# Mixture-of-experts stage: down's rests all on VectorE, the first round's lists and rests reordered, table loads moved

## The chip, the cores and the metric

One core of one Trainium2 chip runs the kernel. The metric is the device time of one launch in microseconds (us). The kernel before takes 1263.15 us, the median of three runs (1261.19, 1263.15 and 1263.32).

## What is computed

The kernel is one decoder layer: token mixing (a gated recurrence and dilated attention), then a hierarchical mixture of experts over 1056 token rows, each followed by a layer norm. The change lies in the second half. Cut to what matters, the reference is:

```python
def hier_moe(u, ...):
    g_logits = u @ w_router_group + b_router_group
    g_idx = top_k(g_logits, 1)
    e_logits = (u @ w_router_expert + b_router_expert)[group g_idx]
    top_v, top_i = top_k(e_logits, 2)
    comb = one_hot(expert_id) * softmax(top_v) * p_group
    for each expert e:
        out += (silu(u @ w_exp_gate[e]) * (u @ w_exp_up[e]) * comb[e]) @ w_exp_down[e]
x = layer_norm(DN_ALPHA * x + gt2 * out, ln2_g, ln2_b)
```

There are 16 experts. An expert's gate and up are 1024 x 512 matrices, its down is 512 x 1024, all float32, 2048 KB each.

## The kernel before

The function `experts` runs from about 703 us to 1209 us of the span. Its small start routes the tokens: `routing` makes lists on VectorE that say which token sits in which row of which tile. A **full tile** has 128 token rows of one expert; what is left over of an expert goes into a **small tile** of 32 rows. The stage is a loop of **rounds**: round t computes full tile t, and beside it the small tile of **visit** t + 1. A visit is one loading of an expert's three matrices. In this run there are 18 rounds (0 to 17), 10 of which bring a new expert to the full tiles. Round 0 and the start of round 1 are written out by hand, for the lists are still being made while they run; `each_round` loops over the others.

A float32 product is made of three fast products: a matrix is split into a rounded **high** part, which ScalarE copies (`split`, `split_down`), and a **rest**, the difference, which VectorE makes (`rest`, four instructions of 128 x 1024 each for gate and for up; `rest_down`, four for down). In the kernel before, VectorE makes the first two rests of down (L2900), and GpSimd the other two (L2859).

The engines go by semaphores, in an order written out by hand:

- TensorE, in round t: gate, up (L3010 to L3012), the small tile's gate and up of visit t + 1 (`small_gate_up`, L3041), the turn of the hidden rows (L3049), the turn of the next x (L2997), the first half of down (L3066, then L3073 and L3074, which need the rest of the hidden rows and the rests of down), the other half, and the small tile's down (L3107).
- VectorE makes the lists (`slots`, `second`, `visiting`, `placing`, `visited`), the rests, the gating (`gated`, L2911; `hidden`, L2918; `small_hidden`, L2923 and L2927), the rest of x (`x_half`, L2907) and the rest of the hidden rows (`hidden_rest`, L2932).
- ScalarE makes the high parts, the tanh, and copies results out of PSUM. It also starts the stores of results.
- SyncE (SP) starts the loads of the matrices: gate and up of visit v when `small_gate_up` of visit v - 1 is over and the raw gate (`s_used[GATE]`) and up (`s_used[UP]`) have been split and their rests made; down when the small tile's down is over and its rests are made (`s_used_d`). One raw copy of each matrix exists, so a load can't start sooner.
- GpSimd fetches the rows of the next tiles with indirect DMAs (`fetch`, `fetch_small`).

The order of VectorE's steps in the first round decides when a raw matrix comes free, and so when the next load starts:

```python
second_visit(v); x_half(0, 0); visiting(v)
rest(0, 0, UP, [0, 1]); x_half(0, 1); small_hidden(0); rest(0, 0, UP, [2, 3])
v.sem_inc(s_used[UP].sem, 1)
rest_down(0, 0); v.sem_inc(s_used_d[0].sem, 1)
gated(0); placing(v); hidden(0); visited(v)
small_hidden(1); hidden_rest(0); x_half(1, 0)
```

`visited` ends with three small instructions that make the rows for the last stage (`y_row`, L2525 to L2528). The last stage (`finish`) needs three tables of 512 KB, `f_gt`, `f_lng` and `f_lnb` (L2677 to L2679), which SP loads early, behind down of visit 1 and ahead of the loop over the visits.

## Time and profile before

| | us |
|---|---|
| median of three runs | 1263.15 |
| profiled execution, its own time | 1265.04 |
| its span, first to last instruction | 1263.3 |
| TensorE busy in the span | 1149.8 (91%) |
| VectorE busy | 631.0 (50%) |
| ScalarE busy | 502.5 (40%) |
| GpSimd busy | 193.0 (15%) |
| mean granted TensorE clock | 0.948 of full speed |

The profiled execution took 1265.04 us, 1.7 us more than its span. The busy share of an engine is a mean over stages with different limits; what a step is worth is read in its own stretch. Times below such as 760.51 are microseconds from the start of the span.

### The profile page before, as it was taken

The numbers are of one execution on the slowest core, as the hardware profiler recorded it, in microseconds if no ns is written. First come the engines' busy times: TensorE is split into PE (matmuls) and PEld (weight loads), VectorE is DVE, ScalarE is ACT, GpSimd is POOL, SyncE is SP. The second block draws the span as 40 slices with busy tenths as digits, with TensorE's granted clock in tenths as the row PEclk, the third lists the DMA queues.
The fourth block names the chain that finished last, engine by engine and source line by source line (L and its number), as shares of the span: only waits on it lengthen the run. The fifth ranks groups of instructions, "written<-read, shape, count | busy, mean of one in ns | idle before, by whom it ended". The sixth has DMA issues, their size and how long they took to land. (4 is left out here: it accounts for less than half of the span.)

```text
span 1263.3 us, 23128 instructions
## 1 busy us (share of the span) xinstructions
PE 1149.8 (91%) x8123; PEld 840.9 (67%) x8124; DVE 631.0 (50%) x1187; ACT 502.5 (40%) x806; POOL 193.0 (15%) x175
## 2 busy tenths in 40 slices
PE   6999899999799998988999198999999999999885
PEld 4799777878455567826886165677777777777651
DVE  2457543443366775646654788662533424411137
ACT  2656434110155564414232425653543534421126
POOL 0000000000000000000434043223202112120056
PEclk8899889999899999888999589999999999999988
DMA  9996941219878997996674748888888897898464
GB/s 332 363 352 234 365 142 42 75 64 334 304 283 299 324 315 238 280 294 192 216 240 171 260 170 318 295 298 315 284 308 311 299 351 262 310 334 299 179 258 174
DMA packets 106431, 331.18 MB, mean 262 GB/s; under 512 B 13917, under 2 KB 24781, under 8 KB 99434
## 3 DMA queue, kind: packets, MB, share of 16 engines
q1 hardware_dynamic: 89226, 292.89, 66.7%
q0 software_dynamic: 6096, 21.24, 5.0%
q10 hardware_dynamic: 11040, 16.13, 3.5%
q8 instruction: 44, 0.72, 0.2%
q14 instruction: 25, 0.20, 0.1%
HBM read 300.91 MB, written 105.60 MB: 322 GB/s over the span
## 5 line engine op out<-in xcount | busy, mean ns | idle before, releaser
L585 PE MATMUL n_psA<-n_wh,u_h 128*128 128x512 f32 (+1 forms) x216 | 88.2, 408 | 0.4 <-DVE n_wl L849 0.4
L587 PE MATMUL n_psA<-n_wh,u_l 128*128 128x512 f32 (+1 forms) x216 | 85.7, 397 | 0.0
L586 PE MATMUL n_psA<-n_wl,u_h 128*128 128x512 f32 (+1 forms) x216 | 85.3, 395 | 0.0
L3041 PE MATMUL e_psA<-e_wgu,e_xsT 128*32 128x256 f32 x1152 | 67.6, 388 | 6.3 <-issue 3.7
L2911 DVE SCALAR_TENSOR_TENSOR e_th<-e_th,e_psG 128x512 f32<-128x512 f32 x18 | 12.4, 687 | 109.4 <-ACT e_th L2730 108.8
L3010 PE MATMUL e_psG<-e_gateh,e_xTh 128*128 128x512 f32 x144 | 59.5, 413 | 4.4 <-issue 4.3
L3041 PEld LDWEIGHTS e_psA<-e_wgu,e_xsT 128*32 128x32 f32 x1152 | 37.7, 112 | 34.1 <-issue 14.0
L1302 ACT ACTIVATE lg<-lg,mn 128x128 f32<-128x128 f32 (+7 forms) x64 | 49.6, 777 | 25.1 <-DVE mn L1241 19.6
L3011 PE MATMUL e_psG<-e_gateh,e_xTl 128*128 128x512 f32 x144 | 57.4, 399 | 0.0
L3012 PE MATMUL e_psG<-e_gatel,e_xTh 128*128 128x512 f32 x144 | 57.4, 398 | 0.0
L2859 POOL TENSOR_TENSOR e_downl<-e_wd,e_downh 128x1024 fp32r<-128x1024 f32 x20 | 52.3, 2637 | 32.6 <-ACT e_downh L2715 32.6
L3010 PE MATMUL e_psG<-e_uph,e_xTh 128*128 128x512 f32 x144 | 57.0, 396 | 0.0
L3011 PE MATMUL e_psG<-e_uph,e_xTl 128*128 128x512 f32 x144 | 56.9, 395 | 0.0
L3012 PE MATMUL e_psG<-e_upl,e_xTh 128*128 128x512 f32 x144 | 56.9, 395 | 0.0
L1236 DVE CUSTOM_DVE_ANT_0 lg<-a_psS,bias 128x512 f32<-128x512 f32 (+3 forms) x96 | 49.4, 552 | 10.1 <-DMA bias<-in_k_bias 5.9
L2892 DVE TENSOR_TENSOR e_gatel<-e_wgu,e_gateh 128x1024 fp32r<-128x1024 f32 x40 | 47.1, 1238 | 10.4 <-ACT e_gateh L2708 10.0
L1161 PE MATMUL a_psS<-kT,qT 64*128 64x512 f32 (+3 forms) x192 | 45.1, 549 | 5.1 <-DVE mn L1236 3.6
L2892 DVE TENSOR_TENSOR e_upl<-e_wgu,e_uph 128x1024 fp32r<-128x1024 f32 x40 | 46.4, 1220 | 6.0 <-issue 5.9
L1145 POOL MEMSET a_mbias<- 128x1024 f32 x1 | 1.0, 951 | 312.0 <-POOLq L135 312.0
L2750 ACT COPY e_y<-e_psY 128x512 f32<-128x512 f32 x36 | 21.1, 587 | 67.8 <-PE e_psY L3074 42.7
L587 PEld LDWEIGHTS n_psA<-n_wh,u_l 128*128 128x128 f32 (+1 forms) x216 | 39.0, 180 | 11.6
L585 PEld LDWEIGHTS n_psA<-n_wh,u_h 128*128 128x128 f32 (+1 forms) x216 | 39.1, 181 | 11.3 <-DVE n_wl L849 0.8
(515 smaller groups left out, 2701.4 us busy)
## 6 DMA issues: line engine op xcount, KB each, us to landing
e_wgu<-in_w_exp_gate SPq DMA_DIRECT2D x18, 2048.0 KB
e_wgu<-in_w_exp_up SPq DMA_DIRECT2D x18, 2048.0 KB
e_wd<-in_w_exp_down SPq DMA_DIRECT2D x18, 2048.0 KB, 9.8
out_k_s<-in_cache_win_k SPq DMA_DIRECT2D x8, 4088.0 KB, 24.7
out_v_s<-in_cache_win_v SPq DMA_DIRECT2D x8, 4088.0 KB, 34.7
a_wring<-in_w_ada SPq DMA_DIRECT2D x16, 1024.0 KB, 5.4
n_wr<-in_w_in SPq DMA_DIRECT2D x20, 512.0 KB, 11.1
scratch_y<-e_y ACTq DMA_DIRECT2D x36, 256.0 KB, 7.4
```

The lines of the kernel that those rows point to most:

```text
L585: nc.tensor.matmul(dst, lh, rh, start=(k == 0), stop=False)
L586: nc.tensor.matmul(dst, lh, rl, start=False, stop=False)
L587: last = nc.tensor.matmul(dst, ll, rh, start=False, stop=(k == KD - 1))
L1161: nc.tensor.matmul(psS[:, hh, k % 2, 0:m], qT[half, p, t * P:(t + 1) * P], kT[half, p, 512 * c:512 * c + m], start=True, stop=True).then_i ...
L1236: nc.vector.tensor_tensor_reduce(out=lg[:, s % 3, hh, 512 * c:512 * c + m], in0=psS[:, hh, k % 2, 0:m], in1=bias[:, lo:lo + m], scale=-0.1 ...
L1302: nc.scalar.activation(lg[:, s % 3, hh, 0:keys], lg[:, s % 3, hh, 0:keys], ACT.Exp, scale=-1.0, bias=mn[:, s % 3, hh, 0:1], accum_out=den[ ...
L2859: nc.gpsimd.tensor_tensor(wd[L_][:, k, :], ew["down"][:, k, :], wd[H_][:, k, :], ALU.subtract).then_inc(s_dp.sem, s_dp.unit)
L2892: nc.vector.tensor_tensor(w[j][L_][:, 2 * i:2 * i + 2, :], ew["gu"][:, j, 2 * i:2 * i + 2, :], w[j][H_][:, 2 * i:2 * i + 2, :], ALU.subtra ...
L3010: nc.tensor.matmul(dst, left[H_], right[H_], start=first, stop=False)
L3011: nc.tensor.matmul(dst, left[L_], right[H_], start=False, stop=False)
L3012: return nc.tensor.matmul(dst, left[H_], right[L_], start=False, stop=last)
L3041: last = nc.tensor.matmul(small_gu[SMALL * j:SMALL * (j + 1), :], xsT[:, k, :], ew["gu"][:, :, k, j * P:(j + 1) * P], start=(k == 0), stop ...
```

## The change

Five things change, all in `experts` and `routing`:

1. All four rests of down are made by VectorE; GpSimd's `rest_down` goes, and with it its semaphores.
2. In the first round VectorE makes three of up's rests ahead of the second half of x, then all the lists (`visiting`, `placing`, `visited`) ahead of down's rests. Two of gate's rests of visit 1 come ahead of `small_hidden(1)`. The three `y_row` instructions become `y_rows`, ahead of the loop of rounds.
3. ScalarE copies the small x of visit 1 and the result of the first small tile ahead of the split of gate of visit 1.
4. The four stores of the first small tile's result are started by SP, ahead of its load of down of visit 1, and no longer by ScalarE.
5. SP loads the three tables behind its loop over visits 2 to 15, ahead of visits 16 and later.

```diff
@@ GpSimd @@
-            def rest_down(b, t):
-                for k in range(KV, KF):
-                    pool.wait_ge(s_dh.sem, s_dh.at(KF * b + k + 1))
-                    nc.gpsimd.tensor_tensor(wd[L_][:, k, :], ew["down"][:, k, :], wd[H_][:, k, :], ALU.subtract).then_inc(s_dp.sem, s_dp.unit)
@@ VectorE @@
             def rest_down(b, t):
-                for k in range(KV):
+                for k in range(KF):
@@ SP @@
             load_gate_up(second, 1)
+            sp.wait_ge(s_fill.sem, s_fill.at(NT))
+            sp.wait_ge(s_sy.sem, s_sy.at(1))
+            for j in range(QUAD):
+                sp.dma_start(dram["y"][FULL * P:FULL * P + SMALL, j * QD:(j + 1) * QD], ys[SMALL * j:SMALL * (j + 1), :]).then_inc(s_so.sem, 16)
             load_down(second, 1)
+            sp.wait_ge(s_all.sem, s_all.at(1))
+            with sp.Fori(2, NE) as v:
+                visit(v)
             gt, lng, lnb = tables
             sp.dma_start(gt[:, :], ...)
             sp.dma_start(lng[:, :], ...)
             sp.dma_start(lnb[:, :], ...)
-            sp.wait_ge(s_all.sem, s_all.at(1))
-            with sp.Fori(2, NE) as v:
-                visit(v)
@@ ScalarE @@
             small_hidden(0)
+            x_small(1)
+            act.wait_ge(s_sd.sem, s_sd.at(1))
+            nc.scalar.copy(ys[:, :], small_y).then_inc(s_sy.sem, s_sy.unit)
             act.wait_ge(s_turn.sem, s_turn.at(1))
             when_new(act, 1, split, GATE)
-            x_small(1)
-            act.wait_ge(s_fill.sem, s_fill.at(NT))
-            y_small(0)
             weights_and_rows(0)
@@ VectorE, first round @@
             x_half(0, 0)
-            visiting(v)
-            rest(0, 0, UP, [0, 1])
+            rest(0, 0, UP, [0, 1, 2])
             x_half(0, 1)
             small_hidden(0)
-            rest(0, 0, UP, [2, 3])
+            rest(0, 0, UP, [3])
             v.sem_inc(s_used[UP].sem, 1)
+            visiting(v)
+            placing(v)
+            gated(0)
+            visited(v)
+            hidden(0)
             rest_down(0, 0)
-            v.sem_inc(s_used_d[0].sem, 1)
-            gated(0)
-            placing(v)
-            hidden(0)
-            visited(v)
+            v.sem_inc(s_used_d.sem, 1)
+            when_new(v, 1, rest, GATE, [0, 1])
             small_hidden(1)
             hidden_rest(0)
             x_half(1, 0)
-            when_new(v, 1, rest, GATE)
+            when_new(v, 1, rest, GATE, [2, 3])
...
             when_new(v, 1, rest_down)
+            y_rows(v)
             n = each_round(v, one_round)
```

How the instructions stand shows it in three places.

VectorE in round 0, from the second half of x on (`e_upl` is a rest of up, `e_downl` of down, `e_xTl` of x; `begun`, `nbegun` and what follows are the first list). Before:

```order
L2483 TENSOR_TENSOR begun<-placed,table 128x496
L2484 TENSOR_REDUCE nbegun<-begun 128x31
L2485 TENSOR_TENSOR free<-table,nbegun 128x31
L2486 TENSOR_SCALAR turn_f<-nbegun 128x31
L2487 CAST turn_i<-turn_f 1x31
L2892 TENSOR_TENSOR e_upl<-e_wgu,e_uph 128x1024 x2
L2907 TENSOR_TENSOR e_xTl<-e_psT,e_xTh 128x512
L2923 SCALAR_TENSOR_TENSOR e_th_s<-e_th_s,e_psA 128x128
L2927 SCALAR_TENSOR_TENSOR e_h_s<-e_th_s,e_psA 128x128
L2892 TENSOR_TENSOR e_upl<-e_wgu,e_uph 128x1024 x2
L2900 TENSOR_TENSOR e_downl<-e_wd,e_downh 128x1024 x2
L2911 SCALAR_TENSOR_TENSOR e_th<-e_th,e_psG 128x512
```

Changed:

```order
L2885 TENSOR_TENSOR e_upl<-e_wgu,e_uph 128x1024 x3
L2900 TENSOR_TENSOR e_xTl<-e_psT,e_xTh 128x512
L2916 SCALAR_TENSOR_TENSOR e_th_s<-e_th_s,e_psA 128x128
L2920 SCALAR_TENSOR_TENSOR e_h_s<-e_th_s,e_psA 128x128
L2885 TENSOR_TENSOR e_upl<-e_wgu,e_uph 128x1024
L2483 TENSOR_TENSOR begun<-placed,table 128x496
L2484 TENSOR_REDUCE nbegun<-begun 128x31
L2485 TENSOR_TENSOR free<-table,nbegun 128x31
L2486 TENSOR_SCALAR turn_f<-nbegun 128x31
L2487 CAST turn_i<-turn_f 1x31
L2495 TENSOR_TENSOR ahead<-free,free_rank 128x496
```

The first list has moved behind up's last rest, and the second list (`ahead` is its first row) stands where down's rests stood.

VectorE later in the same round, around the rest of the hidden rows (`e_hTl`). Before:

```order
L2522 CAST column_i<-column_f 1x31
L2523 CAST visit_i<-visit_f 1x31
L2525 TENSOR_SCALAR y_row<-slot_f 128x18
L2526 SCALAR_TENSOR_TENSOR y_row<-y_row,slot_f 128x18
L2528 CAST slot_i<-y_row 128x18
L2923 SCALAR_TENSOR_TENSOR e_th_s<-e_th_s,e_psA 128x128
L2927 SCALAR_TENSOR_TENSOR e_h_s<-e_th_s,e_psA 128x128
L2932 TENSOR_TENSOR e_hTl<-e_psH,e_hTh 128x512
L2907 TENSOR_TENSOR e_xTl<-e_psT,e_xTh 128x512
```

Changed, from behind the first of two reads of `turn_i` that `when_new` makes:

```order
L2639 TENSOR_LOAD turn_i
L2639 ISA x2
L2647 COMPARE_AND_BRANCH
L2884 ISA
L2885 TENSOR_TENSOR e_gatel<-e_wgu,e_gateh 128x1024
L2884 REGISTER_ALU
L2885 TENSOR_TENSOR e_gatel<-e_wgu,e_gateh 128x1024
L2647 UNCONDITIONAL_BRANCH
L2916 SCALAR_TENSOR_TENSOR e_th_s<-e_th_s,e_psA 128x128
L2920 SCALAR_TENSOR_TENSOR e_h_s<-e_th_s,e_psA 128x128
L2925 TENSOR_TENSOR e_hTl<-e_psH,e_hTh 128x512
L2900 TENSOR_TENSOR e_xTl<-e_psT,e_xTh 128x512
```

The three `y_row` instructions have left this place, and two of gate's rests, behind a branch, now stand ahead of the rest of the hidden rows; the instructions just above them are the lists' end, `hidden(0)` and down's four rests.

SP, from its loads of gate and up of visit 1 to its loop over the visits. Before:

```order
L2654 DMA e_wgu<-in_w_exp_gate 128x8x512
L2654 DMA e_wgu<-in_w_exp_up 128x8x512
L2660 DMA e_wd<-in_w_exp_down 128x4x1024
L2677 DMA f_gt<-scratch_mod 128x1024
L2678 DMA f_lng<-in_ln_g 128x1024
L2679 DMA f_lnb<-in_ln_b 128x1024
L2681 UNCONDITIONAL_BRANCH
```

Changed:

```order
L2656 DMA e_wgu<-in_w_exp_gate 128x8x512
L2656 DMA e_wgu<-in_w_exp_up 128x8x512
L2679 DMA scratch_y<-e_ys 32x256 x4
L2661 DMA e_wd<-in_w_exp_down 128x4x1024
L2682 UNCONDITIONAL_BRANCH
```

Four stores stand ahead of the load of down, and the three tables have left this place.

## Rows read from the trace of the kernel before

**Rows 1.** The page: the granted clock of TensorE in 40 slices.
```profile
PEclk8899889999899999888999589999999999999988
```
**Rows 2.** Timeline of TensorE, rounds 0 and 1: start us, us, instruction [idle before <-releaser].
```profile
760.51 3.66 PE L3041 MATMUL e_psA<-e_wgu,e_xsT 128*32 128x256 f32 x64 [2.10 <-DMA e_wgu<-in_w_exp_up]
...
766.70 0.50 PE L3073 MATMUL e_psY<-e_downh,e_hTl 128*128 128x512 f32 x1
...
772.46 1.93 PE L3107 MATMUL e_psA<-e_wd,e_hsT 128*32 128x256 f32 x32 [0.28 <-ACT e_hsT L2745]
...
790.08 5.35 PE L3041 MATMUL e_psA<-e_wgu,e_xsT 128*32 128x256 f32 x64 [3.68 <-issue]
795.35 0.66 PE L3049 MATMUL e_psH<-ident,e_h 128*128 128x128 f32 x4
```
**Rows 3.** Windows: stretch, length, busy us of the five engines, PEclk, DMA share, GB/s.
```profile
786.40:790.00 3.60, 0.00 (x0) 0.00 (x0) 2.29 (x3) 2.01 (x4) 0.00 (x0) 1.00 1.06 399
...
791.00:794.00 3.00, 3.00 (x36) 1.91 (x32) 2.07 (x3) 2.80 (x3) 0.00 (x0) 0.50 0.92 362
...
796.00:808.00 12.00, 12.00 (x86) 8.89 (x84) 7.99 (x10) 5.37 (x10) 2.74 (x4) 1.00 0.91 280
```
**Rows 4.** Timeline of VectorE, from round 0 to the start of round 1.
```profile
740.16 0.68 DVE L2483 TENSOR_TENSOR begun<-placed,table 128x496 f32<-128x496 f32 x1
...
746.41 2.35 DVE L2892 TENSOR_TENSOR e_upl<-e_wgu,e_uph 128x1024 fp32r<-128x1024 f32 x2
749.00 6.45 DVE L2900 TENSOR_TENSOR e_downl<-e_wd,e_downh 128x1024 fp32r<-128x1024 f32 x2 [0.24 <-DVE e_upl L2892]
755.69 0.69 DVE L2911 SCALAR_TENSOR_TENSOR e_th<-e_th,e_psG 128x512 f32<-128x512 f32 x1 [0.24 <-DVE e_downl L2900]
...
760.56 0.69 DVE L2918 SCALAR_TENSOR_TENSOR e_h<-e_th,e_psG 128x512 f32<-128x512 f32 x1
...
764.80 0.18 DVE L2525 TENSOR_SCALAR y_row<-slot_f 128x18 f32<-128x18 f32 x1
...
765.96 0.68 DVE L2932 TENSOR_TENSOR e_hTl<-e_psH,e_hTh 128x512 fp32r<-128x512 f32 x1
...
767.67 4.63 DVE L2892 TENSOR_TENSOR e_gatel<-e_wgu,e_gateh 128x1024 fp32r<-128x1024 f32 x4 [0.43 <-issue]
```
**Rows 5.** Timeline of GpSimd: its rests of down in round 0.
```profile
748.18 6.18 POOL L2859 TENSOR_TENSOR e_downl<-e_wd,e_downh 128x1024 fp32r<-128x1024 f32 x2 [1.52 <-ACT e_downh L2715]
```
**Rows 6.** Timeline of SP: down of visit 1, gate and up of visit 2.
```profile
758.48 0.37 SPq L2660 DMA_DIRECT2D e_wd<-in_w_exp_down  x1
...
772.67 0.41 SPq L2654 DMA_DIRECT2D e_wgu<-in_w_exp_gate  x1
778.96 0.40 SPq L2654 DMA_DIRECT2D e_wgu<-in_w_exp_up  x1
```
**Rows 7.** Timeline of ScalarE: the split of gate of visit 2.
```profile
784.43 3.89 ACT L2708 CAST e_gateh<-e_wgu 128x1024 fp32r<-128x1024 f32 x4 [2.52 <-DMA e_wgu<-in_w_exp_gate]
```
**Rows 8.** Timeline of VectorE: rests of down of visit 1 and round 1.
```profile
780.30 5.04 DVE L2900 TENSOR_TENSOR e_downl<-e_wd,e_downh 128x1024 fp32r<-128x1024 f32 x2 [1.65 <-issue]
785.75 0.69 DVE L2911 SCALAR_TENSOR_TENSOR e_th<-e_th,e_psG 128x512 f32<-128x512 f32 x1 [0.42 <-DVE e_downl L2900]
787.75 4.63 DVE L2892 TENSOR_TENSOR e_gatel<-e_wgu,e_gateh 128x1024 fp32r<-128x1024 f32 x4 [1.31 <-ACT e_gateh L2708]
```
**Rows 9.** Timeline of VectorE, round 2: gating behind the rests of down.
```profile
813.23 0.69 DVE L2911 SCALAR_TENSOR_TENSOR e_th<-e_th,e_psG 128x512 f32<-128x512 f32 x1 [3.88 <-ACT e_th L2730]
```
**Rows 10.** Timeline of SP: the load of up of visit 16.
```profile
1123.04 0.37 SPq L2654 DMA_DIRECT2D e_wgu<-in_w_exp_up  x1
```
**Rows 11.** Timeline of TensorE: the small tile's gate and up of visit 16.
```profile
1141.90 3.66 PE L3041 MATMUL e_psA<-e_wgu,e_xsT 128*32 128x256 f32 x64
```
**Rows 12.** Timeline of TensorE: another pause, early in the kernel.
```profile
173.07 3.72 PE L559 MATMUL n_psQ<-one_col,sq 128*128 128x1 f32 x18 [2.20 <-ACT sq L740]
```
**Rows 13.** Windows, as rows 3: TensorE behind that pause.
```profile
174.00:179.00 5.00, 5.00 (x20) 4.51 (x20) 2.36 (x2) 1.99 (x2) 0.00 (x0) 0.50 0.34 113
```

More of the change, by code:

```diff
@@ L2524, in visited, with y_rows @@
         v.sem_inc(s_all.sem, s_all.unit)
+    def y_rows(v):
+        st = tl
         st.link(nc.vector.tensor_scalar(y_row[:, :, :], slot[:, :, :], -float(P * FULL), 0.0, ALU.add, ALU.max))
@@ L2528, in visited @@
         st.link(nc.vector.tensor_copy(route["slot"][:, :, :], y_row[:, :, :]))
-    return load, prepare, tokens, exponentials, sums, slots, listed, second, visiting, placing, visited, s_ready, s_turn, s_all, s_list
+    return load, prepare, tokens, exponentials, sums, slots, listed, second, visiting, placing, visited, y_rows, s_ready, s_turn, s_all, s_list
 def experts(nc, a, out, dram, ident, logits, route, ew, s_rows, s_fill, tables, s_tables, late_x, s_late):
@@ L2614, in experts @@
         tile_expert = lambda t: t[:, 0:(NT + 1) * NE].rearrange("p (t e) -> p t e", t=NT + 1)
-        load_routes, prepare, place_tokens, exponentials, sums, slots, listed, second_visit, visiting, placing, visited, s_ready, s_turn, s_all, s_list = routing(
+        load_routes, prepare, place_tokens, exponentials, sums, slots, listed, second_visit, visiting, placing, visited, y_rows, s_ready, s_turn, s_all, s_list = routing(
             nc, a, ident, logits, route, ew, new_sem, sb, at_down, at_y, tile_expert(psY[:, 0, :]), tile_expert(psY[:, 1, :]), psH[:, 0, 0:COLS])
@@ L2657, in load_down @@
                 sp.wait_ge(s_sd.sem, s_sd.at(v))
-                for s in s_used_d:
-                    sp.wait_ge(s.sem, s.at(v))
+                sp.wait_ge(s_used_d.sem, s_used_d.at(v))
                 sp.dma_start(ew["down"][:, :, :], a["w_exp_down"][ds(e, 1), :, :].rearrange("o (k p) f -> p (o k) f", p=P)).then_inc(s_d_w.sem, s_d_w.unit)
@@ L2695, in _ @@
                     sp.wait_ge(s_sd.sem, s_sd.at(n + 1))
-                    for s in s_used_d:
-                        sp.wait_ge(s.sem, s.at(n + 1))
+                    sp.wait_ge(s_used_d.sem, s_used_d.at(n + 1))
                 sp.dma_start(late_x["rows"][t][0:m, :], dram["x1"][t * P:t * P + m, :]).then_inc(s_late[t].sem, s_late[t].unit)
@@ L2981, in _ @@
             v.wait_ge(s_sd.sem, s_sd.at(n + 1))
-            for s in s_used_d:
-                v.wait_ge(s.sem, s.at(n + 1))
+            v.wait_ge(s_used_d.sem, s_used_d.at(n + 1))
             for k in range(2):
```

26 lines of the change are left out of this document (7 added, 19 removed).

## The prediction

> **What bounds the kernel now.** I read the page first, then the timelines of TensorE, VectorE, SP and ScalarE around the first two rounds of the experts, and the windows that give the granted clock. The slices of the clock stand at 9 tenths from 758 to 1200 us [rows 1], so what the clock loses in the rounds is short. From 796 us on TensorE goes through the rounds almost without a pause (busy for all 12 us of 796 to 808, [rows 3]), so whatever other engines win there is hidden. What can still be won lies in rounds 0 and 1, where TensorE stood twice, both times at the small tile's gate and up, whose load of up had not landed: 2.10 us ahead of 760.51 and 3.68 us ahead of 790.08 [rows 2]. Behind the second pause the granted clock was 0.50 of full speed, the lower of its two levels (1.2 of 2.4 GHz), from 791 to 794 us [rows 3], and the same 64 matmuls took 5.35 us where they had taken 3.66 [rows 2]. Second pause and slow clock are 3.68 + 1.69 = 5.4 us. So the question is when TensorE comes to the turn of round 1's hidden rows, which it reached at 795.35 [rows 2]; from there the rounds run on as they do.
>
> **VectorE in round 0.** Before, VectorE worked from 740 us on almost without a pause. Its two rests of down took 6.45 us (3.2 each) beside GpSimd's two, which took 6.18 [rows 4, 5]; a rest without GpSimd beside it took 1.18 (two of up: 2.35) [rows 4]. All four on VectorE are therefore 4.7 us, and moving them home saves VectorE 1.7 us, not costs it. I now walk the new order with the old durations. Three of up's rests follow x at 740.2 and end at 743.7; the second half of x waits for ScalarE as before and ends, with the small tile's gating, where the pair of up's rests began, 746.41; the last rest of up ends at 747.6, and 0.24 passes to the next step. The first list takes 2.15 (it ran from 740.16, and up's rests followed it at 742.31); gating and second list took 4.87 (755.69 to 760.56), `hidden` and third list 4.24 (760.56 to 764.80) [rows 4]. That ends at 747.83 + 2.15 + 4.87 + 4.24 = 759.1. Down's rests: 763.8. A wait and a branch, 0.24 + 0.43; two of gate's rests (half of 4.63, [rows 4]); a wait of 0.25; the small gating, 0.53; the rest of the hidden rows, 0.68: it ends at 768.3. Before, it ended at 766.64 [rows 4].
>
> **What TensorE does with that.** Whether up of visit 1 lands earlier (its issue moves 1.2 us forward, for up's rests end that much earlier) I cost at nothing: TensorE starts the small tile at 760.5 at the latest, and then stands at L3073, which started at 766.70 right behind the rest of the hidden rows [rows 2]. It now starts at 768.35: **a new stall of 1.65 us**. ScalarE's copies of x and of the first small result move ahead of its split of gate; the small result is there when TensorE comes to its pause at 760.51 - 2.10 = 758.4 [rows 2], so the split runs to 763.3, still ahead of the rests that use it. The four stores that SP now starts delay nothing but its load of down, and that waits longer for the rests: it moves from 758.48 [rows 6] to 764.2. Its 2 MB, at the 399 GB/s of [rows 3] 5.3 us, and some 2 us of start land at 771.5 to 772; TensorE, which came to them at 772.46 with a wait of 0.28 for ScalarE [rows 2], comes at 773.8. That cover is 2 us; without it the stall would grow by what is lacking.
>
> That wait goes, so TensorE is 1.4 us late until up of round 1 ends at 787.8 in place of 786.40 [rows 3]. Gate of visit 2 is free when its last rest is made: 768.9 + 0.4 + 2.35 = 771.7, and SP's issue comes at 772.05 in place of 772.67 [rows 6]; up's issue moves by only 0.15, from 778.96 to 778.8, for ScalarE's half of x, and so up's rests, follow TensorE's down. Before, gate landed 11.8 us behind its issue (784.43, [rows 7]), and up 5.6 behind gate, which is 2 MB at that rate. I take up's landing as following gate's: 790.0 less 0.6, and add up to 0.3 for x rows and results that now move 1.5 us later, into the same stretch. 
>
> So the second pause shrinks from 3.68 to about 1.8 us, less than the 2.10 us ahead of 760.51 that left the clock whole [rows 1, 2], and I take the clock as whole: the small tile ends at 793.3. Then VectorE's `hidden(1)` must be there. Down's rests of visit 1: four at 1.22, no GpSimd beside them, from 780.1, end at 785.0 (before 785.34, [rows 8]); `y_rows` now stand here, 0.63; with the 0.42 of [rows 8] the gating starts at 786.05, against 785.75. Behind it come 0.69 + 1.31 + 4.63 [rows 8], 0.35 and `hidden` itself, 0.69: 793.7. TensorE reaches the turn at 793.8, not 795.35: **a gain of 1.5 us**, bound by VectorE.
>
> **The rest of the rounds.** In rounds with a new expert VectorE gets two rests more, 2.4 us. Behind the rests of down it then waited 3.88 us for ScalarE's tanh [rows 9], so 1.4 us of idle time stays; nothing on TensorE waits. GpSimd's rests go out of a time in which nobody waited for them. Down's loads start up to 2 us earlier, behind gate and up on the same queue: nothing.
>
> **The tables.** At the start they ran right behind down of visit 1 (758.48, [rows 6]); nobody waited for what came behind them, so their leaving gains nothing. Now 1.5 MB, 3.9 us at 399 GB/s, run ahead of gate and up of visit 16. Up was issued at 1123.04 [rows 10] and needed at 1141.90 [rows 11]. With the 11.1 us that up of visit 2 took from issue to use it lands at 1134, with the tables at 1138; TensorE is there at 1140.4. Cost zero; if the tables went at half the rate, 1142, a pause of 1.6 us. The last stage still has them long before it starts.
>
> **Sum.** The profiled execution, 1265.04 us, lies 1.9 above the median shown and 1.7 above its own span. Taking 1.5 off makes 1263.5, a ratio of 0.9988; on the median, 1263.15, that is **1261.6 us**. A measurement of this kernel can tell about 0.2% (2.5 us) from no change, so this is no change by that bound.
>
> **Rivals.**
> (a) *The clock falls behind the new stall, and it gets slower.* Behind a pause of 2.20 us at 173 us [rows 12] the clock was at its lower level for at least 5 us [rows 13]; the new stall is 1.65 us and comes 5.6 us behind one of 2.10. For: two pauses close together. Against: neither is longer than one that left the clock whole. At half speed from 768.4 for 6 us TensorE loses 3 us: the load then waits for nobody, up of round 1 ends at 790.8, and half of down, the x behind it, up's rests and `hidden(1)` come 2 us later: 795.7. That is 0.4 us slower, 1263.5; with down of visit 1 landing 2 us late on top, 1265.5. It decides once the stall passes some 2 us.
> (b) *The second pause keeps its clock loss.* If up lands at 790.6 or later, the pause is 2.8 us and more; with 1.7 us lost as before, the turn comes at 795.9, 0.6 slower: 1263.7.
> (c) *VectorE is quicker than I make it*, the stall is gone and up of visit 2 is issued 1.5 us earlier: at most the 5.4 us less what `hidden(1)` holds back, some 3 to 4 us: 1259.5. For: VectorE loses its contention with GpSimd. Against: the durations I used are already those without it, and `y_rows` stands in front of the gating.
> (d) *The tables hold up visit 16*: 1.6 us of pause less the gain: 1263.2, or 1265 with the clock's loss.
>
> **How the numbers follow.** My forecast 0.50, (a) 0.16, (b) 0.10, (c) 0.16, (d) 0.08. The range reaches from (c)'s 1259.0 to 1265.0 at the upper ends of (a) and (d). Faster by over 0.2% (below 1260.6) takes (c) and a quarter of the upper half of my own case's bounds: 0.24; slower (above 1265.7) the ends of (a) and (d): 0.10; between them 0.66.
>
> **What would show it.** The pair of VectorE and GpSimd rests gone from GpSimd's rows; VectorE's four rests of down in round 0 at 1.2 us each; L3073 starting near 768.3 with a wait on the rest of the hidden rows; the small tile of visit 2 at about 3.7 us with a pause under 2.1 us ahead of it and the clock whole; the turn at 793 to 794.5; down's load of visit 1 issued near 764; no pause of TensorE ahead of visit 16. I am wrong if L3073 starts before 767.5, if the clock falls between 766 and 796, or if the rounds behind 800 change their length.

## The result and the profile after

The changed kernel took 1266.56 us (median of 20 runs, 1260.88 to 1269.2), the kernel before on the same chip 1261.61 us (median of 20). The ratio is **1.0034, 95% interval 1.0021 to 1.0047**: slower by 0.34%, or 4.3 us. The forecast was 1261.6, which is 0.9988 of the 1263.15 that the kernel before was put at from three runs, so no change, with a range up to 1265.0. (That the kernel before itself came to 1261.61 over 20 runs is a coincidence.) The profiled execution of the changed kernel took 1268.85 us, with a span of 1267.1.

In that span TensorE's first small tile of the experts starts 2.26 us earlier than before, at 738.12 against 740.38. Nothing ahead of it was changed, and over all runs below this moment lies anywhere from 732 to 744 us; it is left out of the accounts. From there I cut the span into three (the ends of the spans are known to 0.1 us):

| | before | after | difference |
|---|---|---|---|
| stretch 1: first small tile to the turn of round 1's hidden rows | 54.97 | 58.11 | +3.14 |
| from there to the last matmul of the experts | 409.35 | 410.09 | +0.74 |
| last stage: from there to the end | 58.60 | 60.78 | +2.18 |

TensorE after, timeline, as [rows 2]:

```profile
758.46 3.66 PE L3035 MATMUL e_psA<-e_wgu,e_xsT 128*32 128x256 f32 x64 [2.29 <-DMA e_wgu<-in_w_exp_up]
...
767.21 0.80 PE L3064 MATMUL e_psY<-e_downh,e_hTl 128*128 128x512 f32 x1 [2.63 <-DVE e_hTl L2925]
...
791.18 5.12 PE L3035 MATMUL e_psA<-e_wgu,e_xsT 128*32 128x256 f32 x64 [3.24 <-issue]
796.23 0.66 PE L3043 MATMUL e_psH<-ident,e_h 128*128 128x128 f32 x4
```

The second row is the new stall: TensorE waits 2.63 us for the rest of the hidden rows and goes on 29.09 us behind the start of the first small tile. Before, it did so at 26.32 us and without a wait. The first matmul behind it takes 0.80 us instead of 0.50. The windows, as [rows 3], say why:

```profile
762.00:766.50 4.50, 2.34 (x16) 1.53 (x12) 2.88 (x5) 3.12 (x5) 0.00 (x0) 1.00 0.77 269
767.00:770.00 3.00, 2.79 (x7) 2.21 (x8) 3.00 (x4) 1.63 (x2) 0.00 (x0) 0.50 0.57 232
...
791.00:794.00 3.00, 2.82 (x28) 1.61 (x32) 2.17 (x3) 2.98 (x4) 0.00 (x0) 0.50 0.74 296
```

TensorE was busy for 2.34 of the 4.5 us from 762 on, and then the granted clock stood at 0.50, its lower level, from 767 to 770. It fell again from 791 to 794, behind the second pause, as it had before [rows 3]. VectorE shows where the stall comes from, as [rows 4, 8]:

```profile
756.24 0.69 DVE L2911 SCALAR_TENSOR_TENSOR e_h<-e_th,e_psG 128x512 f32<-128x512 f32 x1 [0.22 <-DVE visit_i L2523]
756.85 4.63 DVE L2893 TENSOR_TENSOR e_downl<-e_wd,e_downh 128x1024 fp32r<-128x1024 f32 x4
763.44 2.36 DVE L2885 TENSOR_TENSOR e_gatel<-e_wgu,e_gateh 128x1024 fp32r<-128x1024 f32 x2 [1.97 <-issue]
...
766.47 0.68 DVE L2925 TENSOR_TENSOR e_hTl<-e_psH,e_hTh 128x512 fp32r<-128x512 f32 x1
...
773.89 4.63 DVE L2885 TENSOR_TENSOR e_upl<-e_wgu,e_uph 128x1024 fp32r<-128x1024 f32 x4 [0.76 <-issue]
```

Down's four rests took 4.63 us and ended at 761.48, in the time of before at 763.74, as forecast (763.8). Then VectorE stood for 1.97 us at a branch for which I had put 0.67. SP and ScalarE show what followed, as [rows 6, 7]:

```profile
761.75 0.41 SPq L2661 DMA_DIRECT2D e_wd<-in_w_exp_down  x1
770.42 0.42 SPq L2656 DMA_DIRECT2D e_wgu<-in_w_exp_gate  x1
778.81 0.37 SPq L2656 DMA_DIRECT2D e_wgu<-in_w_exp_up  x1
```

```profile
791.02 3.88 ACT L2712 CAST e_uph<-e_wgu 128x1024 fp32r<-128x1024 f32 x4 [2.03 <-DMA e_wgu<-in_w_exp_up]
```

Up of visit 2 was issued 40.69 us behind the first small tile (before 38.58) and split, so landed, at 52.90. The same split in the kernel before:

```profile
789.91 3.89 ACT L2708 CAST e_uph<-e_wgu 128x1024 fp32r<-128x1024 f32 x4 [1.59 <-DMA e_wgu<-in_w_exp_up]
```

That is 49.53. So the load came 3.37 us late: 2.11 by its issue and 1.26 by the longer way (12.21 us against 10.95). Less 0.23 for the small tile (5.12 against 5.35) this is the +3.14 of stretch 1.

The last stage, GpSimd's first gather and ScalarE's first instruction, after and then before:

```profile
1214.12 0.96 POOL L3217 DMA_INDIRECT f_y<-scratch_y,slot_i  x1 [33.08 <-issue]
...
1211.63 1.28 ACT L3293 ACT_TABLE_LOAD   x1 [4.68 <-PEq L135]
```

```profile
1209.93 0.95 POOL L3227 DMA_INDIRECT f_y<-scratch_y,slot_i  x1 [30.28 <-POOLq L135]
...
1209.19 1.28 ACT L3303 ACT_TABLE_LOAD   x1 [3.88 <-PEq L135]
```

The gather came 2.49 us behind the moment when ScalarE went on, before 0.74, and the idle time is put down to "issue", which means that GpSimd waited for nothing that the timeline names. I call this the gather's lag. The view of the DMA queues has more. It counts packets of a kind "instruction". One of them lies between ScalarE's first instruction and the gather in the changed kernel, and here is the window of 1212.1 to 1212.8 us around it, then the whole of that stretch in the kernel before (1209.19 to 1209.93):

```profile
q14 instruction: 1, 0.01, 4.3%
```

```profile
DMA packets 0, 0.00 MB, mean 0 GB/s; under 512 B 0, under 2 KB 0, under 8 KB 0
```

The packet has 8 KB, starts 0.57 us behind ScalarE's first instruction and takes 0.48 us, and the gather comes 1.92 us behind its start.

The tables cost nothing: the round that ends with visit 16's small tile took 25.96 us in both. The +0.74 in the middle is +0.30 in round 2, +0.19 in round 3 and +0.23 in the last round; the others agree within 0.05.

### The profile page after: what moved, and what is told of

It is laid out like the page before. It is cut to its first block and busy times, and to the rows that moved or that the text cites. A ratio compares the mean times of both kernels' runs of the same rounds, so it can differ in the third digit from the quotient of the medians.

```text
span 1267.1 us, 22931 instructions
## 1 busy us (share of the span) xinstructions
PE 1150.5 (91%) x8123; PEld 839.3 (66%) x8124; DVE 644.2 (51%) x1207; ACT 503.1 (40%) x806; POOL 141.6 (11%) x155
## 5 line engine op out<-in xcount | busy, mean ns | idle before, releaser
L2893 DVE TENSOR_TENSOR e_downl<-e_wd,e_downh 128x1024 fp32r<-128x1024 f32 x40 | 46.3, 1220 | 22.8 <-ACT e_downh L2719 22.8
L586 PEld LDWEIGHTS n_psA<-n_wl,u_h 128*128 128x128 f32 (+1 forms) x216 | 39.2, 182 | 10.7
```

What stands on the lines that cost most here:

```text
L586: nc.tensor.matmul(dst, lh, rl, start=False, stop=False)
L2893: nc.vector.tensor_tensor(wd[L_][:, k, :], ew["down"][:, k, :], wd[H_][:, k, :], ALU.subtract).then_inc(s_dl.sem, s_dl.unit)
```

## The experiments

Each ran 12 executions beside the kernel before on the same chip (e2: 11). One profile each gives the stretches, so a stretch is that of one execution; the ratio is to the kernel before on the same chip.

| kernel | stretch 1 | gather's lag | last stage | ratio, 95% interval |
|---|---|---|---|---|
| before | 54.97 | 0.74 | 58.60 | |
| after | 58.11 | 2.49 | 60.78 | 1.0034 (1.0021 to 1.0047) |
| e1 | 54.98 | 2.53 | 61.09 | 1.0030 (1.0015 to 1.0044) |
| e2 | 56.84 | 2.63 | 61.73 | 1.0025 (1.0010 to 1.0041) |
| e3 | 54.67 | 2.61 | 60.51 | 0.9995 (0.9973 to 1.0018) |
| e4 | 55.11 | 2.52 | 60.99 | 1.0020 (1.0004 to 1.0036) |
| e5 | 58.53 | 0.73 | 59.58 | 1.0016 (0.9996 to 1.0035) |
| e6 | 57.73 | 0.72 | 59.16 | 1.0035 (1.0018 to 1.0052) |
| e7 | 53.95 | 0.73 | 58.85 | 1.0000 (0.9980 to 1.0021) |
| e8 | 54.55 | 0.73 | 60.56 | 1.0006 (0.9987 to 1.0024) |
| e9 | 53.08 | 0.73 | 59.26 | 1.0016 (0.9998 to 1.0035) |
| e10 | 52.98 | 0.73 | 58.52 | 0.9989 (0.9965 to 1.0012) |
| e11 | 55.12 | 0.73 | 59.19 | 1.0021 (1.0001 to 1.0040) |
| e12 | 52.69 | 0.73 | 58.57 | 1.0005 (0.9984 to 1.0025) |
| e13 | 54.77 | 0.73 | 58.66 | 1.0000 (0.9985 to 1.0016) |
| e14 | 58.09 | 0.73 | 58.43 | 1.0004 (0.9983 to 1.0026) |
| e15 | 53.36 | 0.73 | 58.77 | 0.9974 (0.9953 to 0.9996) |

### e1: gate's rests moved back

```diff
             v.sem_inc(s_used_d.sem, 1)
-            when_new(v, 1, rest, GATE, [0, 1])
             small_hidden(1)
             hidden_rest(0)
             x_half(1, 0)
-            when_new(v, 1, rest, GATE, [2, 3])
+            when_new(v, 1, rest, GATE)
```

> Edit: the changed kernel with all four of gate's rests of visit 1 behind the first half of x of round 1, as in the kernel before; no branch stands right behind down's rests. Stretch 1 is from the start of the small tile's gate and up in round 0 to the turn of round 1's hidden rows (before 54.97 us, changed 58.11). Theory A (the branch and the two rests of gate, 1.97 + 2.36 us, make the rest of the hidden rows late; the stall of 2.6 us takes the clock down): that rest ends 3 to 4 us earlier, the stall is under 0.5 us, the clock stays whole from 766 to 771, and stretch 1 is 54.0 to 55.5; the time falls by about 3 us, to 0.9975 of the changed kernel and about 1.001 of before. Rival B (the stores that SP starts, ScalarE's new order or the lists ahead of down's rests make it late): stretch 1 stays above 57.

TensorE's timeline in e1:

```profile
760.95 0.40 PE L3063 MATMUL e_psY<-e_downh,e_hTl 128*128 128x512 f32 x1
...
784.62 5.35 PE L3034 MATMUL e_psA<-e_wgu,e_xsT 128*32 128x256 f32 x64 [3.75 <-issue]
789.89 0.66 PE L3042 MATMUL e_psH<-ident,e_h 128*128 128x128 f32 x4
```

The stall is gone, and stretch 1 is 54.98, as before: two of gate's rests with their branch, and nothing else of the change, made the rest of the hidden rows late. But stretch 1 is not shorter than before either, though the load of gate was issued 0.06 us earlier behind the first small tile and up 0.09 (32.23 and 38.49): the second pause stands as it stood. The time did not follow: it was to fall to about 1.001 of before, and stayed at 1.0030 where the changed kernel has 1.0034. The last stage stayed long.

### e2: tables early

```diff
+            sp.dma_start(gt[:, :], ...)
+            sp.dma_start(lng[:, :], ...)
+            sp.dma_start(lnb[:, :], ...)
             sp.wait_ge(s_all.sem, s_all.at(1))
             with sp.Fori(2, NE) as v:
                 visit(v)
-            sp.dma_start(gt[:, :], ...)
-            sp.dma_start(lng[:, :], ...)
-            sp.dma_start(lnb[:, :], ...)
```

> Edit: the changed kernel with the three tables loaded ahead of SP's loop again, behind down of visit 1. Theory A (the tables cost nothing, early or late): stretch 1 within 0.6 us of the changed kernel's 58.11 and the last stage (last matmul of the experts to the end) within 0.5 us of its 60.8; same time within 0.1%. Rival C (the tables behind the loop cost the 2.2 us that the last stage lost): the last stage goes back to about 58.6 us, and the time falls by 2 us.

The last stage stayed long (61.73, 0.95 more than in the changed kernel, where I had allowed 0.5), so rival C, the tables, falls. Stretch 1 was 1.3 us shorter than in the changed kernel, outside the 0.6 I allowed; I do not put that down to the tables. Here the clock fell already at the small tile of visit 1:

```profile
758.73 5.35 PE L3035 MATMUL e_psA<-e_wgu,e_xsT 128*32 128x256 f32 x64 [2.17 <-DMA e_wgu<-in_w_exp_up]
...
767.62 0.50 PE L3064 MATMUL e_psY<-e_downh,e_hTl 128*128 128x512 f32 x1 [1.08 <-DVE e_hTl L2925]
```

Of TensorE's 1.69 us lost there most lay inside the wait for VectorE, which shrank to 1.08 us and took no clock. The length of a pause of about 2.1 us does not tell whether the clock falls behind it: the same matmuls behind 2.29 us in the changed kernel went at full clock.

### e3: down's rests alone

```diff
-        KV = KF // 2
+        KV = KF
 @block.gpsimd
-            def rest_down(b, t):
-                for k in range(KV, KF):
-                    ...
-                when_new(pool, t + 1, rest_down)
-            rest_down(0, 0)
```

> Edit: the kernel before with one part of the change alone: VectorE makes all of down's rests and GpSimd none; the order of the lists, the stores and the tables as before. Theory A: VectorE's four rests of down take 4.7 us in place of 6.45, so the rest of the hidden rows ends 1 to 1.7 us earlier; TensorE waits for nobody there; stretch 1 is 53.5 to 55.0, the rounds behind it are as before, and the time is 0.999 to 1.000 of before. Rival D (the shorter program of GpSimd costs the last stage its 2.2 us, by the idle time of GpSimd ahead of its first fetch there): the last stage is 60.5 or more here too, against 58.6, and the time is 1.000 to 1.002.

Stretch 1 was 54.67, the rest of the hidden rows 0.8 us earlier, and TensorE waited for nobody, as A has it. The last stage was long (60.51) with the gather's lag at 2.61, as rival D (GpSimd's shorter program) has it. Nothing else of the change is in this kernel, so the gather's lag comes with GpSimd's rests going. The time, 0.9995, does not show it: it lies below D's range, with an interval of 0.2% either way.

### e4: products in the stall

```diff
+                    if isinstance(t, int):
+                        for _ in range(3):
+                            nc.tensor.matmul(psG[:, GATE, :], ident[:, :], ident[:, :].unsqueeze(1).to_broadcast([P, QUAD, P]), start=True, stop=True)
                     pe.wait_ge(s_hc.sem, s_hc.at(t + 1))
```

> Edit: the changed kernel with three products of 128x512 whose result nobody reads, on TensorE in round 0, ahead of its wait for the rest of the hidden rows: the wait stays, but TensorE is busy for most of it. Theory A with the clock's share in it: the stall shrinks from 2.6 us to under 1, the clock stays whole behind it, the stretch from there to the turn of the next x goes from 3.36 back to about 2.0 us, and stretch 1 is 1 to 1.6 us shorter than 58.11: 56.5 to 57.1; time 0.999 of the changed kernel. Rival E (the clock behind this stall has no part, the next load and the second pause set the end): stretch 1 stays within 0.5 us of 58.11.

Stretch 1 was 55.11, 3 us less than in the changed kernel, a larger gain than I expected. As in e2 the clock fell at the small tile of visit 1 (5.32 us), not behind the stall; then the second pause was 1.83 us and left it whole. So rival E (the clock has no part) falls by this profile, but one profile doesn't say which pause pays.

### e5, e6: GpSimd's program as long as before

```diff
 e5, the changed kernel:
             n = each_round(pool, one_round)
+            for _ in range(53):
+                pool.sem_inc(s_pass, 1)
 e6, e1:
+            for _ in range(53):
+                pool.sem_inc(s_pass, 1)
             prepare(pool)
```

> Edit: the changed kernel with 53 semaphore increments that nobody waits for on GpSimd, behind its rounds, where it is idle for 30 us: its program has 300 instructions again, as before (247 without them). In the last stage of the changed kernel GpSimd's first gather comes 2.5 us behind the moment when the other engines go on, before 0.74. Theory D (the place of the last stage's code in GpSimd's program): the first gather follows within 1 us, the last stage (last matmul of the experts to the end) takes 58.5 to 59.3 in place of 60.8, and the time falls by 1.5 to 2 us against the changed kernel, to about 1.002 of before; stretch 1 stays at 56.5 to 58.5. Rival F (GpSimd is late because it no longer makes rests, or because of the barrier): 2.4 to 2.6 us and 60.5 or more, as in the changed kernel.

> Edit: e1 (gate's rests behind x) with the same 53 increments on GpSimd, but at the start of its part of the experts, long before the last stage. Theory D in its strict form (only the place counts, not that GpSimd has just run near it): the first gather of the last stage follows the other engines within 1 us, the last stage takes 58.5 to 59.3 against 61.1 in e1, stretch 1 stays 54.7 to 55.3, and the time comes within 0.1% of before. Rival G (what helps is running instructions just ahead of the last stage): the last stage stays at 60.5 or more here, though the increments behind the rounds mend it.

GpSimd's first gather and ScalarE's first instruction of the last stage, in e5 and in e6:

```profile
1214.53 0.96 POOL L3219 DMA_INDIRECT f_y<-scratch_y,slot_i  x1 [32.28 <-POOLq L135]
...
1213.80 1.28 ACT L3295 ACT_TABLE_LOAD   x1 [4.56 <-PEq L135]
```

```profile
1216.97 0.96 POOL L3218 DMA_INDIRECT f_y<-scratch_y,slot_i  x1 [30.93 <-POOLq L135]
...
1216.25 1.28 ACT L3294 ACT_TABLE_LOAD   x1 [4.49 <-PEq L135]
```

The lag is 0.73 and 0.72 us, as before, wherever the 53 increments stand. So it is where the last stage's instructions lie in GpSimd's program that decides: theory D in its strict form. Rivals F (the missing rests or the barrier) and G (having just run near the place) fall. All twelve profiles with 300 instructions there (the kernel before, e5 to e15) have 0.72 to 0.74, the five with 247 have 2.49 to 2.63. The packets of the kind "instruction" part the same way: in each of the five one of 8 KB starts between ScalarE's first instruction and the gather, 1.92 to 2.04 us ahead of the gather; in none of the twelve does one. The view doesn't name the engine that it is for.

The Trainium skill, Runtime: NRT & Kernel Launch, section Instruction fetch mechanics, says that a taken branch to code that is not loaded makes the engine wait for it. The trace agrees: a branch stands between the rounds and the last stage, and the packet of 1212.20 us lies in the wait. The counts alone would not have told me which of the two programs waits.

Neither time shows what the lag costs: e5 is 0.0018 below the changed kernel with intervals of 0.0013 and 0.0019 either way, and its last stage (59.58) is 0.3 us over its range.

e6 took 1.0035, not the 1.000 I expected: GpSimd's increments stand ahead of its part of the lists, the first small tile started at 743.62, the latest of all, and up of visit 2 landed 1.5 us later than in e1 (its pause 4.96 us). Whether the place of the padding costs that, one profile doesn't show; e11 repeats it behind the rounds.

### e7, e8: TensorE kept busy in its pauses

```diff
+                for _ in range(fill):
+                    nc.tensor.matmul(psH[:, :, :], ident[:, :], ..., start=True, stop=True)
                 for s in s_gu_w:
                     pe.wait_ge(s.sem, s.at(v + 1))
...
-            small_gate_up(1)
+            small_gate_up(1, 2)
...
+            one_round(1)
-            n = each_round(pe, one_round)
+            n = each_round(pe, one_round, 2)
```

> Edit: e3 (the kernel before, VectorE makes all of down's rests) with the 53 increments behind GpSimd's rounds, TensorE's round 1 written out ahead of its loop, and products whose result nobody reads in its two pauses: 2 ahead of the small tile of visit 1, 3 ahead of that of visit 2. Theory A with the clock: the clock stays whole in both pauses, the small tile of visit 2 takes 3.7 us in place of 5.35, stretch 1 is 52.8 to 53.5 against 54.67 in e3 (bound by up of visit 2 and by VectorE's gating), the last stage 58.5 to 59.3; the time is 0.997 to 0.999 of before. Rival H (the clock falls whatever TensorE does there, or the written-out round costs TensorE as much): stretch 1 stays at 54.3 or more and the time at 0.999 to 1.001.

> Edit: the changed kernel with the 53 increments behind GpSimd's rounds and products nobody reads in all three pauses of TensorE: 2 ahead of the small tile of visit 1, 3 ahead of the wait for the rest of the hidden rows, 3 ahead of the small tile of visit 2 (round 1 written out). All waits of the change stay; only the clock's losses go. Theory A: the late rest alone costs about nothing, its price is the clock: stretch 1 is 53.5 to 54.5, less than before's 54.97, the last stage 58.5 to 59.3, and the time 0.998 to 1.000 of before. Rival E (the waits themselves cost, through the later issue of up of visit 2): stretch 1 stays at 55.5 or more and the time at 1.001 or more.

In both the clock stayed whole and the small tile of visit 2 took 3.66 us. In e8, where the late rest of the changed kernel is still there, stretch 1 is 54.55, against 58.53 in e5. The fair comparison is e7, with the same products and no late rest, 53.95; the kernel before (54.97) pays for its clock at the second pause. So with the clock whole the late rest costs 0.6 us in these profiles, and most of its price there goes by the clock. The part that rival E named is left: up of visit 2 was issued 39.60 us behind the first small tile, 1.02 later than before. H falls by the stretch, though e7's 53.95 missed its range by 0.45, for up of visit 2 landed 1.3 us later than in e3, and its time is the one that H named. e8's time (1.0006) and last stage (60.56) lie over their ranges, the stage by 1.3 us; the cause of that is open.

### e9, e10: the branch's two reads made once

```diff
             hidden(0)
+            b1, b0 = turn_of(v, 1), turn_of(v, 0)
             rest_down(0, 0)
             v.sem_inc(s_used_d.sem, 1)
-            when_new(v, 1, rest, GATE, [0, 1])
+            with v.If(b0 < b1):
+                rest(b1, 1, GATE, [0, 1])
```

The other branches of visit 1 are changed in the same way; in e10, on e7, the reads stand behind `visited`.

> Edit: e5 (the changed kernel, GpSimd padded behind its rounds) where VectorE reads the two numbers that say whether visit 1 brings a new expert once, ahead of down's rests, and not again at each of its four branches. In the changed kernel VectorE stood 1.97 us at the branch behind down's rests. Theory A in full (those 1.97 us are the two reads, which can't start before the rests are complete, and the branch itself is small): it stands 0.3 to 0.9 us there, the rest of the hidden rows ends 1.1 to 1.6 us earlier, TensorE's stall is 1.0 to 1.5 us in place of 2.6 to 3.0, which no longer takes the clock down, and stretch 1 is 54.5 to 56.0 in place of 58.1 (changed kernel) and 58.5 (e5); time 1.000 to 1.001 of before. Rival I (the taken branch itself, or the fetching of what is behind it, is the price): VectorE still stands 1.5 us or more there and stretch 1 stays at 57.5 or more.

> Edit: e7 (the order of the kernel before, down's rests on VectorE, GpSimd padded, TensorE kept busy in its two pauses) with the same single read ahead of visit 1's branches. Theory A: the three branches of visit 1 cost VectorE 0.3 to 0.9 us less each, the load of up of visit 2 is issued 0.5 to 1.5 us earlier and lands that much earlier, stretch 1 is 52.8 to 53.5 in place of e7's 53.95; time 0.997 to 0.9995 of before, the fastest so far. Rival J (up's landing is set by gate's and by the traffic, not by its own issue): stretch 1 stays within 0.4 us of 53.95.

VectorE in e9:

```profile
759.13 4.65 DVE L2895 TENSOR_TENSOR e_downl<-e_wd,e_downh 128x1024 fp32r<-128x1024 f32 x4 [0.88 <-issue]
764.21 2.36 DVE L2887 TENSOR_TENSOR e_gatel<-e_wgu,e_gateh 128x1024 fp32r<-128x1024 f32 x2 [0.43 <-DVE e_downl L2895]
```

The branch fell from 1.97 to 0.43 us: rival I (the branch itself) falls. But the two reads cost 0.88 where they now stand, so the rest came only 0.55 us earlier, and the stall was 2.42, not 1.0 to 1.5. The clock fell behind it all the same. Here is the window behind the stall, then SP's load of up of visit 2 and its small tile:

```profile
769.50:772.80 3.30, 3.30 (x12) 2.69 (x11) 1.78 (x3) 1.46 (x4) 0.50 (x2) 0.50 0.64 215
```

```profile
777.83 0.37 SPq L2656 DMA_DIRECT2D e_wgu<-in_w_exp_up  x1
```

```profile
788.93 3.66 PE L3042 MATMUL e_psA<-e_wgu,e_xsT 128*32 128x256 f32 x64
```

Up of visit 2 was issued 38.40 us behind the first small tile, against 40.27 in e5 and 38.58 before, so it had landed when TensorE came, and stretch 1 was 53.08 with stall and slow clock still in it. In this profile they cost nothing by themselves; what counted was when up was issued. The time did not move from e5's, though the stretch was 5.4 us shorter. Down's rests are followed by a wait for their completion; reads behind it can't be hidden. In e10 up of visit 2 was issued 1.20 us earlier than in e7 and landed 0.97 earlier; stretch 1 was 52.98, as A has it. Its time lies below that of before, but by less than can be told.

### e11, e12, e13: both causes undone, and a third

e11 is e1 with e5's increments, e12 is e3 with them, e13 is e11 with this:

```diff
+            for _ in range(5):
+                act.sem_inc(s_pass, 1)
             exponentials(act)
```

> Edit: e1 (the changed kernel with all of gate's rests of visit 1 behind the first half of x) with GpSimd's 53 increments behind its rounds. If the two causes found so far are all, it undoes both: stretch 1 is 54.7 to 55.3, the last stage 58.5 to 59.6, and the time 0.999 to 1.001 of before. If a third cause is left (e6, the same with the increments in front, took 1.0035 of before, with stretch 1 at 57.73): the time is 1.002 or more.

> Edit: e3 (the kernel before with down's rests all on VectorE) with GpSimd's 53 increments behind its rounds. It shows what that part of the change is worth when GpSimd's program is as long as before. Theory A: stretch 1 is 54.4 to 55.0, the last stage 58.5 to 59.3, the time 0.998 to 1.000 of before: no difference that can be measured. Rival K (VectorE quicker by 1.7 us is worth it): 0.9975 or less.

> Edit: e11 (both causes undone) with 5 semaphore increments that nobody waits for on ScalarE, at the start of its part of the experts: its program has 956 instructions again, as before (951 in every kernel made from the changed one). In all of those the last store of a result is started 0.47 us behind the end of its copy (0.16 in the kernel before and those made from it), the four stores of round 1's small result take 2.08 us to start (1.79), round 2 takes 25.83 to 25.86 (25.54), and from the last matmul of the experts to the last stage it is 5.0 to 5.6 us (4.5). Theory L (these follow from where ScalarE's instructions lie in its program): all four come back to the values of before, within 0.1 us for the store, 0.15 for the rounds and 0.3 for the way to the last stage; stretch 1 is 54.7 to 55.3, and the time 0.999 to 1.001 of before. Rival M (they follow from the order of the work: the stores that SP starts, the tables, ScalarE's new order): they stay as in e11.

e12 gave the time of before (its stretch 1, 52.69, lay below its range): down's rests on VectorE alone are worth nothing that can be measured. e11 should have done so too, and took 1.0021. What was left stood in ScalarE's stores. The first row is the start of the four stores of round 1's small result, the second the last store of a result, in the changed kernel:

```profile
811.14 2.08 ACTq L2765 DMA_DIRECT2D scratch_y<-e_ys  x4
...
1206.36 0.59 ACT L2754 COPY e_y<-e_psY 128x512 f32<-128x512 f32 x1 [1.20 <-PE e_psY L3088]
1207.42 0.36 ACTq L2756 DMA_DIRECT2D scratch_y<-e_y  x1
```

and in e13:

```profile
806.83 1.83 ACTq L2765 DMA_DIRECT2D scratch_y<-e_ys  x4
...
1201.37 0.59 ACT L2754 COPY e_y<-e_psY 128x512 f32<-128x512 f32 x1 [1.21 <-PE e_psY L3091]
1202.12 0.36 ACTq L2756 DMA_DIRECT2D scratch_y<-e_y  x1
```

The last store is started 0.16 us behind its copy again, not 0.47; the four stores take 1.83 us, not 2.08; round 2 is 25.59 (e11: 25.86) and the way from the last matmul to the last stage 4.52 (5.15). The time is 1.0000 of before. Five increments that nobody waits for bring all four rows back, so L holds and M falls: where ScalarE's instructions lie, 951 of them against 956. A packet of the kind "instruction" goes with it: behind the last matmul one of 8 KB starts after 0.72 to 0.81 us in the eight profiles with 956 instructions, and after 1.75 to 1.81 in the nine with 951. Two of the rows have a second part, though: in e7, e10, e12 and e15, which have 956, the four stores take 1.98 to 2.00 us and round 2 25.72 to 25.76.

### e14, e15: what the order itself costs

e14 is e5 with e13's increments: only the order of the work is still changed. e15 adds e9's single read and two products in each of TensorE's three pauses.

> Edit: the changed kernel with its own order of all work, and both programs as long as before (53 increments behind GpSimd's rounds, 5 at the start of ScalarE's part of the experts). What is left of the change is the order, with the late rest of the hidden rows. Last stage 58.5 to 59.0, way to it 4.5, round 2 at 25.6 in every case. Theory A (the late rest with the clock costs 3 us in most executions): stretch 1 is 57 to 58.7 and the time 1.0015 to 1.003 of before. Rival N (the loss of stretch 1 in the profiles is chance, and the lengths of the two programs were nearly all of it): the time is 0.999 to 1.001 of before.

> Edit: e14 with the single read ahead of visit 1's branches on VectorE (as e9) and products nobody reads in TensorE's three pauses, 2 in each (round 1 written out). Theory A: the rest comes 0.5 us earlier, the clock stays whole, stretch 1 is 52.5 to 54.0, the last stage 58.5 to 59.0, and the time 0.997 to 0.9995 of before, 3 to 5 us below e14. Rival N: the time is within 1 us of e14.

TensorE in e15, and the window of the old stall:

```profile
760.97 0.50 PE L3083 MATMUL e_psY<-e_downh,e_hTl 128*128 128x512 f32 x1 [0.44 <-DVE e_hTl L2929]
...
782.19 3.66 PE L3051 MATMUL e_psA<-e_wgu,e_xsT 128*32 128x256 f32 x64 [0.15 <-issue]
785.78 0.66 PE L3059 MATMUL e_psH<-ident,e_h 128*128 128x128 f32 x4
```

```profile
758.42:764.72 6.30, 5.86 (x25) 3.86 (x24) 5.18 (x8) 5.00 (x7) 0.31 (x2) 1.00 0.86 335
```

e14's profile has stretch 1 at 58.09, as A says, with everything else as before. Its time, 1.0004, lies below A's range and in that of N, and its interval takes in both theories. e15 took 1258.66 us, **0.9974 of before (0.9953 to 0.9996)** and 4.0 us below e14, run beside it: the fastest, and the only one whose interval lies wholly below the kernel before; by the two ratios it is some 0.6% below the changed kernel. But e15 also takes away VectorE's repeated reads and the clock's loss at the second pause, which the kernel before has too, so its gain is not the price of the late rest.

That price can be read from four kernels that make a square, with the ratios to before:

| | both programs short | both as long as before |
|---|---|---|
| late rest of the hidden rows | after, 1.0034 | e14, 1.0004 |
| gate's rests behind x, no late rest | e1, 1.0030 | e13, 1.0000 |

Making GpSimd's and ScalarE's programs as long as before takes 0.0030 off in both rows, 3.8 us; taking both rows together I estimate 0.0016 either way from the intervals. Taking the late rest away changes 0.0004 in both columns, and -0.0005 from e5 to e11; together that is 0.0001, by the same estimate 0.0014 either way. So the lengths of the two programs account for most of the 4.3 us. How it divides between the two is not shown: neither alone is clear of the intervals. The 3.1 to 3.4 us (0.0025 to 0.0027) by which the late rest lengthens stretch 1 in the profiles do not appear in the times, and why is open. Profiles of the order with the late rest and no products show 56.8 to 58.5 (four of them) and 53.1 (e9), those without it 52.7 to 55.1 and, in e6, 57.7.

## Why the prediction was wrong

Two steps failed. The sum put the removal of GpSimd's instructions, and everything in the rounds and behind them, at nothing; by the times that is where most of the 4.3 us lies. And the walk through rounds 0 and 1 forecast a gain of 1.5 us where the profile shows a loss of 3.14; the times do not show this loss.

- **Down's rests on VectorE, 4.7 us.** Right: 4.63, and they ended within 0.1 us of my 763.8.
- **"A wait and a branch, 0.24 + 0.43."** This step failed. The 0.43 of [rows 4] belongs to a branch behind a step that doesn't wait for its own completion; there the two reads fit beside VectorE's work. The row that was nearest, 1.65 ahead of down's rests in [rows 8], I had and did not use. It was 1.97; the rest of the hidden rows ended at 769.4 in the time of before, not 768.3.
- **The stall of 1.65 us that leaves the clock whole.** It was 2.63, past the 2 us from which rival (a) was to decide, and (a) came: clock at 0.50 for 3 us. I had priced (a) at 0.4 us, or 2.4 with a late load of down; stretch 1 took 3.14 more, since up's load came later than I let it. Rival (b) came with it: the second pause was 3.24 us and kept its clock loss. That the range ended at 1265.0 was a slip of its own, for (a) reached 1265.5.
- **Up of visit 2 follows gate's landing, its issue moves by 0.15.** This failed too. Gate was issued as before (32.30 against 32.29 behind the first small tile), up 2.11 later, for its rests wait for half of x, and that for TensorE. Up landed 10.7 to 12.8 us behind its own issue in before, after and e1 to e6, while its distance from gate's issue goes from 17.0 to 20.8. Its own issue fits the landing better than gate's issue does, and I read the 5.6 us between the two landings as cause where it was spacing. e1 shows the same from the other side: with gate and up issued as before, the pause is as before, and my gain of 1.5 us could not come. The rule of ring order, which I had cited from the Trainium skill, DMA: Bandwidth & Descriptors, section Queues, rings and completion order, is not contradicted.
- **GpSimd's rests go, costing nothing.** This step failed. It was right in the rounds and wrong behind them: in the profile the last stage took 2.18 us more, and the gather's lag alone grew by 1.75. That the length of an engine's program has a price was in none of my cases. e3 and e5 show that the lag comes and goes with it.
- **"The rest of the rounds": nothing.** This failed by ScalarE, of whose program I had not thought: 0.3 us in round 2 and, from e11 to e13, 0.6 us between the last matmul and the last stage, by the place of its instructions. From e11 to e13 the time fell by 0.0021, more than these rows carry, within the intervals. Both lengths together are the 0.0030 of the square.
- **The tables.** Right: nothing, early or late.

By the profiles 3.14 + 0.49 (rounds 2 and 3) + 2.18 make 5.8 us; the measured 4.3 has an interval of 2.6 to 5.9. The two agree, but the square does not bear the 3.14 out.

## What to carry over

Price a branch by what stands ahead of it: reads behind a wait for completion stand open on the path, those beside running work do not. Where a new wait of TensorE is about as long as one behind which its clock fell, put the clock's loss into the sum as well, and if the wait can't go, give TensorE products nobody reads meanwhile. When a change adds or removes instructions on an engine, look in the profile at the first instruction behind each of its far branches, and for packets of the kind "instruction" in the wait ahead of it: a shift by some 50 instructions, or by 5, moved stages that the change never touched. And when a profile gives a step a price of 3 us, compare kernels with and without that step by their times, in more than one setting, before believing it.

## What the runs showed that I had not expected

- The first gather behind the rounds lags by 0.72 to 0.74 us or by 2.49 to 2.63, and the count of GpSimd's instructions (300 or 247) tells which.
- The clock's fall behind a pause of about 2 us is not fixed: at the small tile of visit 1 it fell in e2 and e4 (pauses of 2.17 and 2.04) and not in e6, e11 or the changed kernel (2.33, 1.94, 2.29); at that of visit 2 in e12 it stayed whole even behind 3.21.
- The last round takes from 25.15 to 28.26 us in the profiles, by whether the clock falls behind TensorE's pause of some 3 us at the loop's end. The window behind it in e2, whose last round took 25.47, and in e5, 28.16:

```profile
1185.00:1190.00 5.00, 5.00 (x23) 4.04 (x22) 0.00 (x0) 0.00 (x0) 0.00 (x0) 1.00 0.45 160
```

```profile
1185.00:1190.00 5.00, 3.55 (x8) 2.81 (x9) 0.00 (x0) 0.00 (x0) 0.00 (x0) 0.53 0.89 325
```

With that and the moving start of the first small tile, the profile of one execution carries some us of chance, and a difference of 1 or 2 us has to be read in its own stretch.
